# The down products of a squared-ReLU MLP computed by Strassen's seven block products

**Profiler page.** One profiled execution on the slowest core, in us unless ns is written; L12 is line 12 of the kernel. 1 busy time (PEld: TensorE's weight loads), 2 busy tenths in 40 slices (PEclk: granted clock), 3 DMA queues, 4 the chain that ended last, 5 costly groups with the idle time before them and its releaser, 6 DMA issues. The chain is left out here.

```text
span 3252.6 us, 59877 instructions
## 1 busy us (share of the span) xinstructions
PE 3033.1 (93%) x25454; PEld 2411.6 (74%) x25454; DVE 1839.9 (57%) x2665; ACT 1393.7 (43%) x2369; POOL 669.0 (21%) x542
## 2 busy tenths in 40 slices
PE   8989999999978999999989999889689989799999
PEld 6757788887746788887658888767577777588887
DVE  6665543445665543446665736474476867457464
ACT  6555422235455422234464424345465655244242
POOL 1000311211000310212001101143275746011010
PEclk9989999999989999999999999989899999799999
DMA  4101333332101323332013323335311111133232
GB/s 148 52 2 65 104 97 94 94 96 82 56 5 62 96 96 97 93 98 78 1 53 92 109 85 101 100 104 194 131 49 30 49 36 45 44 98 109 79 99 83
DMA packets 82344, 260.72 MB, mean 80 GB/s; under 512 B 9632, under 2 KB 13216, under 8 KB 81824
## 3 DMA queue, kind: packets, MB, share of 16 engines
q1 hardware_dynamic: 71424, 235.39, 23.0%
q10 hardware_dynamic: 10656, 21.50, 1.8%
HBM read 235.89 MB, written 20.97 MB: 79 GB/s over the span
## 5 line engine op out<-in xcount | busy, mean ns | idle before, releaser
L1698 DVE TENSOR_TENSOR mlp_w_lo<-mlp_ring,mlp_w_hi 128x1024 fp32r<-128x1024 f32 (+1 forms) x211 | 251.7, 1193 | 573.0 <-ACT mlp_w_hi L1675 572.9
L1675 ACT ACTIVATE mlp_w_hi<-mlp_ring 128x1024 fp32r<-128x1024 f32 (+1 forms) x211 | 213.3, 1011 | 642.2 <-PE ps L1636 637.3
L1698 DVE TENSOR_TENSOR ffn_w_lo<-ffn_ring,ffn_w_hi 128x1024 fp32r<-128x1024 f32 (+3 forms) x172 | 224.2, 1304 | 438.2 <-ACT ffn_w_hi L1675 438.2
L1675 ACT ACTIVATE ffn_w_hi<-ffn_ring 128x1024 fp32r<-128x1024 f32 (+3 forms) x172 | 187.3, 1089 | 480.8 <-PE ps L1636 476.0
L1635 PE MATMUL ps<-mlp_more_parts,mlp_w_hi 128*128 128x512 f32 x952 | 372.3, 391 | 0.0
L1634 PE MATMUL ps<-tiles_parts,mlp_w_hi 128*128 128x512 f32 x832 | 329.7, 396 | 1.1 <-issue 1.1
L1634 PE MATMUL ps<-ffn_x_parts,ffn_w_hi 128*128 128x512 f32 x792 | 312.6, 395 | 18.2 <-DVE ffn_x_parts L2413 14.2
L1636 PE MATMUL ps<-tiles_parts,mlp_w_lo 128*128 128x512 f32 x832 | 327.7, 394 | 0.0
L1634 PE MATMUL ps<-mlp_more_parts,mlp_w_hi 128*128 128x512 f32 x760 | 304.7, 401 | 19.1 <-DVE mlp_w_lo L1698 10.8
L1635 PE MATMUL ps<-ffn_x_parts,ffn_w_hi 128*128 128x512 f32 x792 | 310.3, 392 | 0.0
L1636 PE MATMUL ps<-ffn_x_parts,ffn_w_lo 128*128 128x512 f32 x792 | 310.2, 392 | 0.0
(11 more groups left out here) (504 smaller groups left out, 6188.5 us busy)
## 6 DMA issues: line engine op xcount, KB each, us to landing
ffn_ring<-in_w_ffn_up SPq DMA_DIRECT2D x88, 512.0 KB, 3.6
mlp_ring<-in_w_up SPq DMA_DIRECT2D x64, 512.0 KB, 3.6
mlp_ring<-in_w_down SPq DMA_DIRECT2D x64, 512.0 KB, 3.6
rwkv_keep<-ffn_ring ACTq DMA_DIRECT2D x64, 256.0 KB, 2.5
sq<-rwkv_keep SPq DMA_DIRECT2D x64, 256.0 KB, 3.0
ffn_ring<-in_w_ffn_down SPq DMA_DIRECT2D x16, 768.0 KB, 4.2
in_ring<-in_w_in SPq DMA_DIRECT2D x22, 512.0 KB, 3.6
mlp_ring<-in_w_in SPq DMA_DIRECT2D x22, 512.0 KB, 3.6
```

What stands on the lines that cost most here:

```text
L1675: nc.scalar.activation(w.w_hi[:, n % SPLIT, 0:width], w.ring[:, n % RING, 0:width], ACT.Copy).then_inc(s["w_hi_ready"], 1)
L1698: nc.vector.tensor_tensor(w.w_lo[:, n % SPLIT, 0:width], w.ring[:, n % RING, 0:width], w.w_hi[:, n % SPLIT, 0:width].bitcast(F32), ALU.sub ...
```

**Old kernel.**

| what | value |
|---|---|
| time before, median of 3 runs | 3253.92 us (3251.36 to 3256.56) |
| the profiled execution, its own time | 3254.34 us |
| its span in the trace | 3252.6 us |
| PE (TensorE matmul) busy | 3033.1 us, 93% of the span |
| PEld (weight load) busy | 2411.6 us, 74% |
| DVE (VectorE) busy | 1839.9 us, 57% |
| ACT (ScalarE) busy | 1393.7 us, 43% |
| POOL (GpSimd) busy | 669.0 us, 21% |
| granted TensorE clock, mean | 0.97 |

**Reference program.**

```python
u = _rms_norm(x, mlp_norm_g[l]) @ w_up[l]            # (512, 1024) @ (1024, 4096)
x = x + jnp.square(jax.nn.relu(u)) @ w_down[l]       # (512, 4096) @ (4096, 1024)
gate = jax.nn.sigmoid((_rms_norm(x, ple_norm_g[l]) @ w_ple_gate[l]).astype(jnp.float32))
```

**Change tried.** The down product of each MLP is done in four quarters of 1024 hidden channels in place of two halves (an up product of 8 tiles, then a down product over 8 k-tiles). In a quarter, two output tiles form a unit: a 256 x 1024 block of the transposed weights times a 1024 x 512 block of hidden values is cut in 2 x 2 blocks and computed by Strassen's seven block products (in Winograd's form), each of 4 k-tiles, 3 matmuls and 256 columns, 84 matmuls in a unit. The seven are issued as four groups, of two, two, two and one, that write four PSUM banks, where the matmul that opens a bank with `start` stands only in the first two groups. GpSimd forms the four sums of weight blocks in each unit (the first into one of two buffers of its own, the others in place in the ring), VectorE forms four sums of hidden blocks per k-pair and combines the four banks into x, ScalarE copies half a bank and takes over the squaring. The split buffers become three pairs, and a unit takes two ring slots and four splits. Some scratch tiles move; that is left out here, as are the other changes of bookkeeping.

```diff
+A11_B11, A12_B21, S1_T1, A22_T4, S2_T2, S4_B22, S3_T3 = (0, 0), (1, 1), (3, 2), (6, 3), (5, 0), (2, 1), (4, 2)
+PAIR_PRODUCTS = ((A11_B11, A12_B21), (S1_T1, A22_T4), (S2_T2, S4_B22), (S3_T3,))
+PAIR_BANKS = 4
+HALF = S // 2
+class Paired(Linear):
+    def __init__(self, weights, base, tiles, operand, arrived, on_act=None, on_dve=None, on_pool=None, last=0, early=None, early_act=None):
+        Linear.__init__(self, weights, base, tiles, DT, None, arrived, 1, None, on_act, on_dve, on_pool, last=last, early=early)
+        self.operand, self.paired, self.units, self.early_act = operand, True, tiles // 2, early_act
+    def slot_of(self, t, part, which):
+        return self.weights[self.base + (2 * t + which) * 2]
+    def bank(self, t, which=0):
+        return (self.place[t] + which) % self.banks
...
+SUMS_BEFORE = {1: 2, 2: 4, 3: 4}
...
+                raws += 2 if lin.paired else 1
+                splits += len(PAIR_PRODUCTS) if lin.paired else 1
+                ring_free += [splits] * (2 if lin.paired else 1)
+                if lin.paired:
+                    sums_at[n] = len(units)
+                    units.append(n)
+            lin.done.append(splits)
+            tiles += PAIR_BANKS if lin.paired else 1
...
+            if n < len(slots) and slots[n][0].paired:
+                yield "split", n, 0
+                yield "split", n, 1
+                for lin, t in due(n - SPLIT):
+                    yield "step", lin, t
+                for lin, t in begun(n - 1):
+                    yield "early", lin, t
+                yield "split", n, 2
+                for lin, t in due(n - 1):
+                    yield "step", lin, t
+                yield "split", n, 3
+                continue
...
+            def paired_products(n):
+                lin, u, _ = slots[n]
+                tile, late = lin.place[u], DT // 2 - 1
+                begun = set()
+                def product(number, first, last):
+                    for half, (block, into) in enumerate(PAIR_PRODUCTS[number]):
+                        if first == 0:
+                            if half == 0:
+                                pe.wait_ge(s["w_lo_ready"], split_at[n] + number + 1)
+                            if into not in begun and tile + into >= banks:
+                                pe.wait_ge(s["bank_free"][(tile + into) % banks], (tile + into) // banks)
+                        at = HALF if into in begun and (number, half) != (0, 0) and (number >= 2) else 0
+                        psum = m.ps[:, (tile + into) % banks, at:at + HALF]
+                        w_hi, w_lo = (x[:, half] for x in w.parts(split_at[n] + number))
+                        for k in range(first, last):
+                            if u == 0:
+                                lin.arrived(pe, s, k, block)
+                            hi, lo = lin.operand(k, block)
+                            nc.tensor.matmul(psum, w_hi[:, k], hi, start=k == 0 and number < 2, stop=False, skip_group_check=True)
+                            nc.tensor.matmul(psum, w_hi[:, k], lo, start=False, stop=False, skip_group_check=True)
+                            mm = nc.tensor.matmul(psum, w_lo[:, k], hi, start=False, stop=k == late, skip_group_check=True)
+                    for block, into in PAIR_PRODUCTS[number]:
+                        begun.add(into)
+                    if last == late + 1:
+                        mm.then_inc(s["slots_used"], 1)
+                whole = range(len(PAIR_PRODUCTS))
+                if u == 0:
+                    for number in whole[:-1]:
+                        product(number, 0, late)
+                    for number in whole[:-1]:
+                        product(number, late, late + 1)
+                    product(whole[-1], 0, late + 1)
+                else:
+                    for number in whole:
+                        product(number, 0, late + 1)
...
+            def rounded(n, number=0):
+                if (n, number) not in split:
+                    split.add((n, number))
+                    lin, raw, at = slots[n][0], raw_at[n], split_at[n] + number
+                    width = lin.ks * P
+                    if number == 0:
+                        act.wait_ge(s["loaded"][raw % RING], 16 * (raw // RING + 1))
+                    else:
+                        act.wait_ge(s["weights_summed"], 4 * sums_at[n] + SUMS_BEFORE[number])
+                    if at >= w.split:
+                        act.wait_ge(s["slots_used"], at - w.split + 1)
+                    if lin.paired and number == 3:
+                        nc.scalar.activation(w.parts(at)[0][:, 0], w.thirds[sums_at[n] % 2][:], ACT.Copy).then_inc(s["w_hi_ready"], 1)
+                    elif lin.paired:
+                        nc.scalar.activation(w.parts(at)[0], w.halves(raw + number % 2), ACT.Copy).then_inc(s["w_hi_ready"], 1)
...
+            def summed(n):
+                u, first, second = sums_at[n], w.halves(raw_at[n]), w.halves(raw_at[n] + 1)
+                for raw in (raw_at[n], raw_at[n] + 1):
+                    pool.wait_ge(s["loaded"][raw % RING], 16 * (raw // RING + 1))
+                if u >= 2:
+                    pool.wait_ge(s["w_lo_ready"], split_at[units[u - 2]] + len(PAIR_PRODUCTS))
+                nc.gpsimd.tensor_tensor(w.thirds[u % 2][:], first[:, 0], second[:, 0], ALU.subtract).then_inc(s["weights_summed"], 1)
+                pool.wait_ge(s["weights_summed"], 4 * u + 1)
+                nc.gpsimd.tensor_tensor(second[:, 0], second[:, 0], second[:, 1], ALU.add).then_inc(s["weights_summed"], 1)
+            def summed_in_place(n):
+                u, first, second = sums_at[n], w.halves(raw_at[n]), w.halves(raw_at[n] + 1)
+                pool.wait_ge(s["weights_summed"], 4 * u + 2)
+                pool.wait_ge(s["w_lo_ready"], split_at[n] + 1)
+                nc.gpsimd.tensor_tensor(first[:, 0], second[:, 0], first[:, 0], ALU.subtract).then_inc(s["weights_summed"], 1)
+                pool.wait_ge(s["weights_summed"], 4 * u + 3)
+                nc.gpsimd.tensor_tensor(first[:, 1], first[:, 1], first[:, 0], ALU.subtract).then_inc(s["weights_summed"], 1)
             for n in range(len(slots)):
+                for ahead in (n + 1, n + 3):
+                    if ahead in sums_at and ahead - n == (3 if slots[ahead][1] == 0 else 1):
+                        summed(ahead)
+                if n + 1 in sums_at:
+                    summed_in_place(n + 1)
...
+    def turned(self, dve, s, pair):
+        f, sub = self.source(pair), self.nc.vector.tensor_tensor
+        dve.wait_ge(s["hid_squared"], 2 * pair + 2)
+        sub(f[:, T1], f[:, B12], f[:, B11], ALU.subtract).then_inc(s["hid_mixed"], 1)
+        sub(f[:, T3], f[:, B22], f[:, B12], ALU.subtract).then_inc(s["hid_mixed"], 1)
+        dve.wait_ge(s["hid_mixed"], 4 * pair + 1)
+        sub(f[:, T2], f[:, B22], f[:, T1], ALU.subtract).then_inc(s["hid_mixed"], 1)
+        dve.wait_ge(s["hid_mixed"], 4 * pair + 3)
+        sub(f[:, T4], f[:, B21], f[:, T2], ALU.subtract).then_inc(s["hid_mixed"], 1)
+    def rounded(self, act, s, pair):
+        f, k = self.source(pair), pair % (DT // 2)
+        act.wait_ge(s["hid_mixed"], 4 * pair + 1)
+        self.nc.scalar.activation(self.early[k][0], f[:, 0:EARLY_BLOCKS], ACT.Copy).then_inc(s["hid_hi"], 1)
+        act.wait_ge(s["hid_mixed"], 4 * pair + 4)
+        self.nc.scalar.activation(self.rest[k][0], f[:, EARLY_BLOCKS:B12], ACT.Copy).then_inc(s["hid_hi"], 1)
...
+def paired_down(nc, m, a, base, source, quarter, then):
+    copied, mixed, whole = m.sq[:, 0, 0:HALF], m.sq[:, 0, HALF:], m.sq[:, 1, :]
+    def early(dve, s, u):
+        products = [m.ps[:, lin.bank(u, b), :] for b in range(PAIR_BANKS)]
+        number = quarter * (DT // 2) + u
+        dve.wait_ge(s["slots_used"], lin.used(u) - 1)
+        if number:
+            dve.wait_ge(s["x_added"], 2 * number)
+        nc.vector.tensor_tensor(m.x[:, 2 * u, :], m.x[:, 2 * u, :], products[1], ALU.add).then_inc(s["bank_free"][lin.bank(u, 1)], 1)
+        dve.wait_ge(s["down_copied"], number + 1)
+        nc.vector.tensor_tensor(mixed, copied, products[0][:, HALF:], ALU.add).then_inc(s["bank_free"][lin.bank(u, 0)], 1)
+        dve.wait_ge(s["bank_free"][lin.bank(u, 1)], (lin.place[u] + 1) // lin.banks + 1)
+        nc.vector.tensor_tensor(m.x[:, 2 * u, 0:HALF], m.x[:, 2 * u, 0:HALF], copied, ALU.add).then_inc(s["down_mixed"], 1)
+    def early_act(act, s, u):
+        number = quarter * (DT // 2) + u
+        act.wait_ge(s["slots_used"], lin.used(u) - 1)
+        if number:
+            act.wait_ge(s["down_mixed"], 2 * number - 1)
+        nc.scalar.activation(copied, m.ps[:, lin.bank(u, 0), 0:HALF], ACT.Copy).then_inc(s["down_copied"], 1)
+    def finished(dve, s, u):
+        products = [m.ps[:, lin.bank(u, b), :] for b in range(PAIR_BANKS)]
+        number = quarter * (DT // 2) + u
+        first, second = m.x[:, 2 * u, HALF:], m.x[:, 2 * u + 1, :]
+        dve.wait_ge(s["slots_used"], lin.used(u))
```

(131 more changed lines are left out.)

125 lines of the change are left out of this document (91 added, 34 removed).

**Forecast.** The prediction took TensorE as the bound where the change acts, busy in 377.08 of 380 us. Its terms, -26 + 18 + 16 + 4 = +12 us, gave 3266 us, range 3215 to 3305, with slower at 0.52.

**Effect.** The edit cost 1.3% of the run time.

The changed kernel takes 3291.15 us (median of 4 runs, 3290.64 to 3304.57) against 3252.64 us before (median of 4, 3251.02 to 3256.56), a ratio of 1.0131 (95% interval 1.0108 to 1.0154): 1.3% slower. The prediction had 3266 us, with slower at 0.52.

The account below looks back on a forecast made before the run.

Parts of the forecast that it names:

- The gain of 0.12 us per matmul of 256 columns: Down products on TensorE: 84 matmuls at 0.12 us make 10.1 us a unit against 10.9 us, 26 us less for 32 units.
- The way to the other side: 256-column matmuls at 0.11 us, VectorE fitting into gaps, no bank waits: 3215 us; faster by over 0.2% had chance 0.36.
- VectorE nearly full: Down units: splits, adds out of PSUM and adds stretched by GpSimd keep VectorE busy some 9.5 to 10 of 10.1 us.
- Five banks in layer 1: Layer 1's down units: second and fourth block products wait for banks VectorE's combinations free; 1.3 us for 12 units, 16 us.
- The last quarters: Last quarter of each layer: next norm's lo parts add 2.4 us on VectorE, pacing 8 units at 12.3 us; 18 us more.
- Four more turns: Between up and down products: four added turns at 1 us each, 4 us more.

**Why the prediction was right in direction and short in size.**

The forecast was 3266 us, 12 us more than before: 26 us less for the matmuls, 18 us more for the last quarters, 16 us for the banks and 4 us for more turns from up to down. The kernel took 3291.15 us, 38.5 us more, inside the range of 3215 to 3305 us.

The change made the kernel 1.3% slower because the new dependences put waits into TensorE's stream that cost more than the fewer matmuls save. Running layer 1 with six PSUM banks took 18.7 us off the time (3291.15 to 3272.49 us, down products of that layer 209.7 to 189.2 us); moving GpSimd's sums of weights ahead of its step for the next norm took 4.0 and 5.7 us off the last down quarter of layer 0 and of layer 1; and with the banks, this order and ScalarE's order mended together the kernel took 3261.93 us against 3250.06 us before, so 11.9 us of the 38.5 us were left. In the traces the stages that the change touches account for +54.7 us and untouched ones for -18.4 us; with all three mended these are about +26 and -20 us.

- **The gain of 0.12 us per matmul of 256 columns, 10.1 us a unit, 26 us in all.** The pace was right: 0.119 us. An undisturbed unit came to 10.3 us (3.1, 2.9, 2.9 and 1.4 us for the four groups of the third unit in quarter 2 of layer 0) against 11.0 us before (a quarter of 43.9 us). That is 0.7 us x 32 = 22 us. What carried this was the reading that a weight load can start every 0.11 us, as four of them fit in 0.52 us, and is no obstacle although each lasts 0.19 us. The way to the other side, 3215 us by matmuls at 0.11 us and no bank waits, did not come about, and its sum does not come out either: 0.85 us for each of 32 units and 16 us of bank waits off 3266 us give 3223 us.
- **VectorE nearly full, 9.5 to 10 of 10.1 us a unit.** Too high: it is busy in 33.37 of 42.5 us in quarter 2 of layer 0, 8.3 us a unit, and units there run nearly without waits. The stretch by GpSimd is real (a split of 1.22 us takes 2.02 us while GpSimd sums) but hits only some of the splits: 39 of 96 took over 1.4 us. The Trainium skill, in GPSIMD Engine Reference, section Specifications, says that GpSimd shares its SBUF interface with VectorE and contends with instructions of two SBUF inputs. The trace agrees: the split, with two SBUF inputs, stretches, and the 512-column sum with one input out of PSUM stays at 0.68 us while GpSimd works.
- **Five banks in layer 1, 16 us.** A unit fills four banks, and with five it waits for banks that VectorE's combinations of the unit before have to free. The mechanism and nearly the size were right: 20.5 us by the kernel with six banks. What the sum lacked is the loop's full length: it has GpSimd's two sums in place as links. Shortening all four of GpSimd's sums, with five banks, took 25.7 us off that layer (209.7 to 184.0 us), 8.9 us of it in the last quarter.
- **The last quarters, 18 us, because VectorE's load paces them.** The size was low and the reason wrong. The two lo parts of the next norm were priced at 2.4 us a unit on VectorE; its busy time grew by 3.7 us in the whole quarter of four units (33.37 to 37.06 us), 0.9 us a unit. With six banks a last quarter takes 55.5 us against 43 us for the third, 25 us in both layers, while VectorE is busy in 66% of the time. The order in GpSimd's stream holds a good part of it: the next unit's sums of weights stand behind a sum of squares that waits for x. With only their place moved the quarters fell from 56.1 and 56.9 to 52.1 and 51.2 us; with the sums shortened, to 46.1 and 48.0 us. That ScalarE's order was the cause was tested by itself and fell: with its fourth split moved ahead of the norm the quarters took 55.7 and 57.2 us, with a long wait removed and another grown. On top of GpSimd's order layer 0's quarter was 2.8 us shorter, of which the clock (0.92 and 0.97) can be up to 2.4 us. Some 6 to 8 us a quarter stay unexplained.
- **Four more turns, 4 us.** Too low. Not only the added turns cost: the first unit of every quarter takes about 1 us more than the others, the very first quarters of a layer take 3 to 4.5 us more (46.0 and 47.5 us against 43 us with six banks), and the gate products took 6.7 us more for both layers: TensorE waits 2.1 and 2.3 us in them for the norm of their input, and did not before. Priced together these are 28 us: 8 x 1.8 = 14 us for what quarters 2 and 3 take above 4 x 10.3 us, 7.5 us for the first quarters, 6.7 us for the gates. These lengths are measured, but no run takes their causes apart. It is the term that was most too small: 4 us in the forecast, 28 us in the traces.
- **The clock was not in the sum.** Before, the down products ran at a granted clock of 1.00 throughout; after, six of the eight down quarters, all with waits of TensorE, have a mean of 0.91 to 0.97. At 0.213 us a matmul in place of 0.119 us that costs at most 13 us in the eight, and it is contained in the terms above.
- **What brought the total back towards the forecast was in none of the terms:** untouched stages took 18.4 us less in the trace of after, 13 us of it in the two mixers. All other kernels with the change show 4 to 20 us of the same sign, against the one trace of the kernel before. Without it the range's upper end, 3305 us, would just have been passed (3252.6 + 54.7 = 3307 us). So that the total lay inside the range owes something to luck.

**What to carry to other kernels.**

A change that takes work off a saturated TensorE has to be priced as a loop: write down which buffer each group of matmuls needs next, what frees it, and the sum of latencies around, at the narrowest count of buffers that any caller sets (five banks here, not six). Where an engine takes its instructions in the order of the program, ask what stands in front of the instruction that is needed, above all one that waits for late data; here GpSimd idled for 5.31 us with ready work behind it. When a wait is removed and the stage keeps its length, look at the wait that grew: the engine named last in it need not be the one that sets it.

**What the runs showed of the hardware.**

A pause of TensorE can cost more than its length. In the first down quarter of layer 0 TensorE waits 2.16 us, until 394.02 us, and from 395.1 to 401.9 us the granted clock is 0.50. In that stretch three matmuls of 256 columns start in 0.64 us, 0.213 us each (256 columns at 1.2 GHz), in place of 0.119 us:

```profile
394.02 0.39 PE L1745 MATMUL ps<-tiles_parts,mlp_w_hi 128*128 128x256 f32 x1 [2.16 <-DVE mlp_w_lo L1838]
...
399.75 0.41 PE L1746 MATMUL ps<-mlp_more_parts,mlp_w_hi 128*128 128x256 f32 x1
...
400.39 0.41 PE L1746 MATMUL ps<-mlp_more_parts,mlp_w_hi 128*128 128x256 f32 x1
```

It need not come so. With six banks in layer 1 that quarter of layer 0 has the same instructions and waits of 2.2 and 1.7 us, its clock stays at 1.00, and it takes 46.0 us in place of 47.2 us.

In the eight down quarters after the change the mean clock is 0.93, 1.00, 1.00, 0.96 in layer 0 and 0.97, 0.97, 0.97, 0.91 in layer 1. The granted clock is either 1.00 or 0.50 in these stretches, so a mean of 0.91 over 56.9 us is 2 x 0.09 x 56.9 = 10 us at half clock; over all eight it is about 30 us at half clock, which costs at most 30 x (1 - 0.119 / 0.213) = 13 us, part of the +54.7 us and not beside it. The Trainium skill, in TensorE: Matmul & The Clock Gate, section The HAM clock gate, gives start-to-start distances of N / 1.2 GHz at the lower clock and N / 2.4 GHz plus about 2.5 ns at the higher one. The first agrees (0.213 us); by the second 256 columns would take 0.109 us and 512 columns 0.216 us, and here they took 0.119 and 0.227 us, with a new fp32r weight load for each matmul, so the measured pace counts. Beside their columns the 84 matmuls of a unit pay 0.012 us each, 1.0 us, where 48 wider ones paid 0.014 us each, 0.7 us.

The granted clock also differs between these traces where the instructions do not. The first mixer, from 160 to 280 us, in the kernel before and then in the changed one:

```profile
160.00:280.00 120.00, 98.83 (x1428) 66.00 (x1429) 74.08 (x172) 72.31 (x160) 7.71 (x7) 0.86 0.01 2
```

```profile
160.00:280.00 120.00, 98.21 (x1434) 64.47 (x1435) 76.22 (x175) 74.58 (x164) 7.71 (x7) 0.91 0.04 14
```

The mixer took 126.8 us before and 122.1 us after, and the second one 130.4 and 122.1 us. All seven kernels with the change have a clock of 0.90 to 0.92 in that window; of the kernel before there is one trace, with 0.86. Why the clock fell less often is not settled: nothing that ran isolates it.
